# The inputs of a recurrence, prepared another way: the token shift made in a product's copies out, norms kept on 32 columns, a buffer cleared during an attention

### What does this kernel compute?

```python
def rwkv7_branch(pr, mu, w0, w2, a0, a2, g2, k_k, k_a, r_k, ln_w, ln_b):
    prev = jnp.pad(pr[:, :-1], ((0, 0), (1, 0), (0, 0)))
    xs = pr + (prev - pr) * mu                       # the token shift
    ...
    r, k, v, xw, xa, xg = jnp.split(xs, ...)         # 512, 512, 512, 64, 64, 128 columns
    w_log = -jax.nn.softplus(-(w0 + jnp.tanh(xw) @ w2).astype(f32)) - 0.5
    decay = jnp.exp(-jnp.exp(w_log))
    a = jax.nn.sigmoid((a0 + xa @ a2).astype(f32))
    g = jax.nn.sigmoid(xg) @ g2
    kk = heads(k * k_k)                              # 8 heads of 64
    kk = kk / jnp.maximum(jnp.sqrt(jnp.sum(kk * kk, axis=-1, keepdims=True)), 1e-12)
    k_mod = k.astype(f32) * (1.0 + (a - 1.0) * k_a.astype(f32))
    r_h, k_h, v_h = heads(r), heads(k_mod), heads(v)
    y = wkv7_scan(r_h, heads(decay), k_h, kk, heads(a), v_h)
    ...
    bonus = jnp.sum(r_h * k_h * r_k.astype(f32), axis=-1, keepdims=True) * v_h
    out = (y + bonus.reshape(b, s, RWKV_WIDTH)) * g.astype(f32)
```

### What was edited?

- The shift is made as tiles leave the accumulators in `feature_phase`: ScalarE writes mu times the tile, one column to the right, to a buffer that begins with a zero, and VectorE adds it to (1 - mu) times the tile. The parameters, the low-rank weights and the table are loaded after the first weight chunk there.
- `rwkv_prepare` is written anew: low-rank products first; squares on ScalarE; their sums by head with tokens on the partitions (128x32), where root and reciprocal are taken; GpSimd spreads the reciprocal over 64 columns, and TensorE turns it back. GpSimd also takes two of the element-wise products; the constant factor of the decay goes into the exponentials' scale; ScalarE takes the gate's copies; the turning goes by pairs of heads as they come.
- The clearing is issued in the attention `a1`, which waits for it at its end. The zeros are still made in `rwkv_prepare`.

The lines of the old `rwkv_prepare` are left out of the diff; they stand above.

```diff
--- before.py
+++ after.py
-def attention_phase(nc, name, tab, jobs):
+def attention_phase(nc, name, tab, jobs, clear):
...
+        @block.sync
+        def _(sp):
+            clear.write(sp)
+            clear.end(sp)
...
-def feature_phase(nc, name, hT, W, jobs, RAW=2):
+def feature_phase(nc, name, hT, W, jobs, RAW=2, shift=None):
...
+        if shift:
+            older = [s.sb(f"older{i}", [P, SEQ + 1]) for i in range(2)]
+            keep = s.sb("keep", [P, len(jobs)])
+            zeroed, kept, old_done = (s.sem(k) for k in ("zeroed", "kept", "old"))
...
+                if shift and c == 1:
+                    shift["load"](sp)
...
+            def older_part(c):
+                for i, (m, _, n, _, _) in enumerate(jobs):
+                    if m // 2 == c:
+                        if i == 0:
+                            act.wait_ge(zeroed, 2)
+                            act.wait_ge(shift["came"], shift["loads"])
+                        act.wait_ge(mm_done, i + 1)
+                        if i >= 2:
+                            act.wait_ge(ev, i - 1)
+                        act.activation(older[i % 2][:, 1:n + 1], banks[i % BANKS][:, 0:n], ACT.Copy, scale=shift["mu"](i)
+                                       ).then_inc(old_done, 1)
...
+                if shift and c >= 1:
+                    older_part(c - 1)
+            if shift:
+                older_part(chunks[-1])
...
+                    elif m // 2 == c and shift:
+                        if i == 0:
+                            v.wait_ge(shift["came"], shift["loads"])
+                            v.tensor_scalar(keep[:, :], shift["rows"], -1.0, 1.0, ALU.mult, ALU.add).then_inc(kept, 1)
+                            v.wait_ge(kept, 1)
+                        v.wait_ge(old_done, i + 1)
+                        v.scalar_tensor_tensor(out=dst, in0=banks[i % BANKS][:, 0:n], scalar=keep[:, i:i + 1],
+                                               in1=older[i % 2][:, 0:n], op0=ALU.mult, op1=ALU.add).then_inc(ev, 1)
...
+class RwkvTables:
...
+    def load(self, sp):
+        A = self.A
+        sp.dma_start(self.par[:, 0:14], A["rwkv_mu"].rearrange("(m p) -> p m", p=P)).then_inc(self.par_in, 16)
+        for o, n in ((self.W0, "rwkv_w0"), (self.A0, "rwkv_a0"), (self.KK, "rwkv_k_k"), (self.KA, "rwkv_k_a"),
+                     (self.RK, "rwkv_r_k")):
+            sp.dma_start(self.par[:, o:o + 4], A[n].rearrange("(m p) -> p m", p=P)).then_inc(self.par_in, 16)
+        sp.dma_start(self.w2[0:64, :], A["rwkv_w2"]).then_inc(self.w_in, 16)
+        sp.dma_start(self.w2[64:128, :], A["rwkv_a2"]).then_inc(self.w_in, 16)
+        sp.dma_start(self.g2[:, :], A["rwkv_g2"]).then_inc(self.w_in, 16)
+        sp.dma_start(self.rtab[:, :], A["rwkv_table"]).then_inc(self.w_in, 16)
...
+def rwkv_prepare(nc, tab, rt, clear, pr, KR, BT, KDT, Vt, KDt, Bt, PC, bonus, gate):
...
+        moves = ([("v", i) for i in range(NPR)] + [(k, i) for i in range(NPR) for k in ("kd", "b")])
         @block.scalar
         def _(act):
             act.activation(pr[0:64, 12, :], pr[0:64, 12, :], ACT.Tanh).then_inc(low_done, 1)
             act.activation(pr[:, 13, :], pr[:, 13, :], ACT.Sigmoid).then_inc(low_done, 1)
+            for i in range(NPR):
+                act.activation(KDT[:, i, :], pr[:, 4 + i, :], ACT.Square, scale=col(KK + i)).then_inc(sq_done, 1)
             for i in range(NPR):
                 act.wait_ge(lora_mm, 2 * i + 1)
                 act.activation(ld[:, i, :], psA[(2 * i) % 4][:, :], ACT.Sigmoid, bias=col(W0 + i)).then_inc(lora_ev, 1)
                 act.wait_ge(lora_mm, 2 * i + 2)
                 act.activation(a[:, i, :], psA[(2 * i + 1) % 4][:, :], ACT.Sigmoid, bias=col(A0 + i)).then_inc(lora_ev, 1)
+            act.wait_ge(ss_mm, 1)
+            act.activation(st[:, 0, :], psB[:, 0:NT * 8], ACT.Sqrt).then_inc(root_done, 1)
+            def move(n):
+                kind, i = moves[n]
+                dst = dict(v=Vt, kd=KDt, b=Bt)[kind]
+                act.wait_ge(t_done, n + 1)
+                act.activation(dst[:, :, i * P:(i + 1) * P], psT[n % 2][:, :].rearrange("p (t d) -> p t d", t=NT), ACT.Copy,
+                               scale=(-1.0 if kind == "b" else 1.0)).then_inc(t_ev, 1)
             for i in range(NPR):
+                act.wait_ge(before_done, i + 1)
+                act.activation(KR[:, i, 1, :], cs[:, i, :], ACT.Exp, scale=-E05)
+                act.activation(KR[:, i, 0, :], ld[:, i, :], ACT.Exp, scale=-E05)
+                act.activation(BT[:, i, :], cs[:, i, :], ACT.Exp, scale=E05).then_inc(exps_done, 1)
+            act.wait_ge(exps_done, NPR)
+            for i in range(NPR):
+                act.activation(PC[:, i, :], KR[:, i, 1, :].rearrange("p (c t) -> p c t", t=CH)[:, :, CH - 1], ACT.Copy
+                               ).then_inc(pc_done, 1)
+            for i in range(NPR):
+                act.wait_ge(g_mm, i + 1)
+                act.activation(gate[:, i, :], psG[:, :], ACT.Copy).then_inc(g_ev, 1)
+                move(i)
+            for n in range(NPR, len(moves)):
+                move(n)
+        @block.gpsimd
+        def _(pool):
+            def before(i):
+                pool.wait_ge(scan_done, i + 1)
+                pool.tensor_tensor(ld[:, i, :], cs[:, i, :], ld[:, i, :], ALU.subtract).then_inc(before_done, 1)
+            for i in range(2):
+                before(i)
+            pool.wait_ge(inv_done, 1)
+            for t in range(NT):
+                pool.tensor_copy(wide[:, t, :, :], st[:, 2, 8 * t:8 * t + 8].unsqueeze(2).to_broadcast([P, 8, HD])
+                                 ).then_inc(wide_done, 1)
+            for i in range(2, NPR):
+                before(i)
+            for i in range(NPR):
+                pool.wait_ge(kn_done, i + 1)
+                pool.wait_ge(a_done, i + 1)
+                pool.tensor_tensor(a[:, i, :], a[:, i, :], kk[:, i, :], ALU.mult).then_inc(ak_done, 1)
+        @block.vector
+        def _(v):
+            link = Chain(v, v_own)
+            clear.zero(v)
+            v.wait_ge(rt.w_in, 64)
+            link(v.tensor_scalar(rt.par[:, KEEP:KEEP + 4], rt.par[:, KA:KA + 4], -1.0, 1.0, ALU.mult, ALU.add))
+            for i in range(NPR):
+                v.tensor_scalar(kk[:, i, :], pr[:, 4 + i, :], col(KK + i), None, ALU.mult).then_inc(v_own, 1)
+                link.n += 1
+            for i in range(NPR):
+                v.wait_ge(lora_ev, 2 * i + 1)
+                v.tensor_tensor_scan(cs[:, i, :], rtab[:, R_SCAN:R_SCAN + SEQ], ld[:, i, :], 0.0, ALU.mult, ALU.add
+                                     ).then_inc(scan_done, 1)
+            v.wait_ge(root_done, 1)
+            link(v.tensor_scalar(st[:, 1, :], st[:, 0, :], 1e-12, None, ALU.max))
+            v.reciprocal(st[:, 2, :], st[:, 1, :]).then_inc(inv_done, 1)
+            for i in range(NPR):
+                k, r = pr[:, 4 + i, :], pr[:, i, :]
+                v.wait_ge(lora_ev, 2 * i + 2)
+                if i >= 2:
+                    v.wait_ge(bon_mm, i - 1)
+                link(v.tensor_scalar(prod[i % 2][:, :], a[:, i, :], 1.0, col(KA + i), ALU.subtract, ALU.mult))
+                v.scalar_tensor_tensor(out=k, in0=prod[i % 2][:, :], scalar=1.0, in1=k, op0=ALU.add, op1=ALU.mult
+                                       ).then_inc(a_done, 1)
+                v.wait_ge(a_done, i + 1)
+                v.scalar_tensor_tensor(out=prod[i % 2][:, :], in0=r, scalar=col(RK + i), in1=k, op0=ALU.mult, op1=ALU.mult
+                                       ).then_inc(prod_done, 1)
+            for i in range(NPR):
+                k, r = pr[:, 4 + i, :], pr[:, i, :]
+                v.wait_ge(rn_done, i + 1)
+                v.tensor_tensor(kk[:, i, :], kk[:, i, :], psA[i][:, :], ALU.mult).then_inc(kn_done, 1)
+                v.wait_ge(exps_done, i + 1)
+                v.tensor_tensor(KDT[:, i, :], BT[:, i, :], k, ALU.mult).then_inc(kd_done, 1)
+                v.wait_ge(pc_done, i + 1)
+                v.tensor_tensor(KR[:, i, 1, :], KR[:, i, 1, :], r, ALU.mult).then_inc(v_own, 1)
+                link.n += 1
+                v.wait_ge(kn_done, i + 1)
+                v.tensor_tensor(KR[:, i, 0, :], KR[:, i, 0, :], kk[:, i, :], ALU.mult).then_inc(v_own, 1)
+                link.n += 1
+                v.wait_ge(ak_done, i + 1)
+                v.wait_ge(kd_done, i + 1)
+                v.tensor_tensor(BT[:, i, :], BT[:, i, :], a[:, i, :], ALU.mult).then_inc(b_done, 1)
+            v.wait_ge(bon_mm, NPR)
+            v.tensor_copy(bonus[:, :], psB[:, 0:NT * 8]).then_inc(v_own, 1)
         @block.tensor
         def _(pe):
+            def lora(n):
+                i, half = divmod(n, 2)
+                rows = slice(64 * half, 64 * half + 64)
+                pe.matmul(psA[n % 4][:, :], rt.w2[rows, i * P:(i + 1) * P], pr[rows, 12, :], start=True, stop=True
+                          ).then_inc(lora_mm, 1)
+            def by_head(i, src):
                 for t in range(NT):
```

(155 more changed lines are left out.)

### Where does the old version spend its time?

One profiled execution on the slowest core, in us unless ns is written; L12 is line 12 of the kernel. 1 busy time (PEld: TensorE's weight loads), 2 busy tenths in 40 slices (PEclk: granted clock), 3 DMA queues, 4 the chain that ended last, 5 costly groups with the idle time before them and its releaser, 6 DMA issues. The chain is left out here.

```text
span 3888.3 us, 49974 instructions
## 1 busy us (share of the span) xinstructions
PE 3197.4 (82%) x18644; PEld 2588.6 (67%) x18644; DVE 2558.4 (66%) x2920; ACT 1901.4 (49%) x2115; POOL 545.6 (14%) x419
## 2 busy tenths in 40 slices
PE   7376977779999986665877999993888869999994
PEld 5265844668888865452666888883676657888883
DVE  3644345549999974436447999995413548999984
ACT  2221223227777753202514777773313717777762
POOL 0020000002222210000101222221002302222210
PEclk9688987879999997886977999996988979999997
DMA  3701331239999963424135999995411238999992
GB/s 108 270 2 43 93 136 66 79 122 357 370 373 374 365 239 106 175 73 167 50 126 198 372 378 378 382 369 193 149 37 26 54 121 331 373 364 367 363 347 109
DMA packets 228243, 836.39 MB, mean 215 GB/s; under 512 B 70374, under 2 KB 93286, under 8 KB 147452
## 3 DMA queue, kind: packets, MB, share of 16 engines
q1 hardware_dynamic: 196268, 789.89, 55.2%
q0 software_dynamic: 31680, 43.92, 3.2%
q10 hardware_dynamic: 144, 0.52, 0.0%
HBM read 820.26 MB, written 85.43 MB: 233 GB/s over the span
## 5 line engine op out<-in xcount | busy, mean ns | idle before, releaser
L178 DVE TENSOR_TENSOR f3e_w_lo<-f_raw,f3e_w_hi 128x2048 fp32r<-128x2048 f32 x198 | 446.3, 2285 | 6.3 <-ACT f3e_w_hi L173 6.3
L178 DVE TENSOR_TENSOR f2e_w_lo<-f_raw,f2e_w_hi 128x2048 fp32r<-128x2048 f32 x192 | 433.4, 2285 | 5.6 <-ACT f2e_w_hi L173 5.5
L178 DVE TENSOR_TENSOR f1e_w_lo<-f_raw,f1e_w_hi 128x2048 fp32r<-128x2048 f32 x192 | 432.9, 2284 | 6.0 <-ACT f1e_w_hi L173 6.0
L173 ACT ACTIVATE f3e_w_hi<-f_raw 128x2048 fp32r<-128x2048 f32 x198 | 370.9, 1910 | 0.2 <-issue 0.2
L173 ACT ACTIVATE f1e_w_hi<-f_raw 128x2048 fp32r<-128x2048 f32 x192 | 359.9, 1910 | 0.0
L173 ACT ACTIVATE f2e_w_hi<-f_raw 128x2048 fp32r<-128x2048 f32 x192 | 359.7, 1908 | 0.0
L184 PE MATMUL l_psum_acc<-l_w_hi,m_hT_hi 128*128 128x512 f32 x288 | 115.9, 402 | 33.5 <-DVE l_w_lo L178 33.5
L178 DVE TENSOR_TENSOR l_w_lo<-l_raw,l_w_hi 128x512 fp32r<-128x512 f32 x70 | 48.4, 692 | 120.6 <-ACT l_w_hi L173 120.6
L1909 POOL DMA_INDIRECT ybuf<-f3e_y,f_dst x32 | 70.1, 2190 | 341.4 <-DVE f3e_y L2115 341.4
L1909 POOL DMA_INDIRECT ybuf<-f2e_y,f_dst x32 | 67.9, 2120 | 341.4 <-DVE f2e_y L2115 341.4
L1909 POOL DMA_INDIRECT ybuf<-f1e_y,f_dst x32 | 67.9, 2123 | 339.2 <-DVE f1e_y L2115 339.2
(11 more groups left out here) (804 smaller groups left out, 9004.8 us busy)
## 6 DMA issues: line engine op xcount, KB each, us to landing
f_raw<-in_moe_w_dram SPq DMA_DIRECT2D x390, 1024.0 KB, 7.5
f_raw<-in_w_gate_dram SPq DMA_DIRECT2D x64, 1024.0 KB, 7.9
f_raw<-in_w_up_dram SPq DMA_DIRECT2D x64, 1024.0 KB, 7.4
f_raw<-in_w_down_dram SPq DMA_DIRECT2D x64, 1024.0 KB, 6.8
ybuf<-m_zeros SPq DMA_DIRECT2D x11, 2048.0 KB, 18.8
h_adaw<-in_ada_w_dram SPq DMA_DIRECT2D x16, 1024.0 KB, 7.0
he_adaw<-in_ada_w_dram SPq DMA_DIRECT2D x16, 1024.0 KB, 5.8
l_raw<-in_w_in_dram SPq DMA_DIRECT2D x56, 256.0 KB, 2.7
```

The costliest lines, as they stand in the source:

```text
L173: return act.activation(dst, src, ACT.Copy)
L178: return v.tensor_tensor(dst, src, hi.bitcast(F32), ALU.subtract)
```

### How long did it take before?

| | us |
|---|---|
| median of three runs (lowest, highest) | 3890.79 (3884.72, 3893.08) |
| the profiled execution's own time | 3890.4 |
| its span in the profile | 3888.3 |

### Faster or slower?

The edit saved 1.4% of the run time.

The changed kernel takes 3835.06 us (median of four runs, 3833.19 to 3837.71), the kernel before 3890.18 us beside it (four runs): a ratio of 0.986, with a 95% interval of 0.9843 to 0.9878. That is 55.1 us less; 3841 us were forecast, in a range of 3828 to 3856.

A forecast was written before the change was run, and what follows sets the result against it. The prediction took VectorE to bound the rewritten stage, in a serial kernel. Its sum was 3890.8 - 52 + 1 + 1 + 1 = 3842 us; it predicted 3841 us, between 3828 and 3856, with a 0.96 chance of faster.

The forecast's parts named there:

- The size of the new stage: Rewritten prepare stage before the chunks: about 56 us, with block entry, where 108 stood, 52 us less.
- TensorE ending last: In the new prepare stage TensorE was expected to finish last, with VectorE ending its factors earlier, at about 42.
- tables and low-rank products: TensorE's first work in the new prepare stage, estimated at 12 us.
- the norms' sums by head: TensorE's sums in the new prepare stage: 7.5 us over four pairs, at 1.87 us for four such matmuls.
- root, spreading and turning back: Term of the new prepare stage, after the sums by head: 10 us.
- the bonus sums: TensorE's sums in the new prepare stage, after root, spreading and turning back: 7.5 us again.
- turnings and gate products: End of the new prepare stage: ten turnings of 1.4 to 1.8 us and three gate products, 17 to 20 us.
- VectorE's own estimate: In the new prepare stage VectorE was to end its factors at about 42 us, earlier than TensorE.
- the last copy: Dense product, with the shift now beside it: only its last copy grows, by about 1 us.
- late weights: Dense product: the ten small loads may hold the second weight chunk for 1 to 3 us; 1 in the sum.
- it just covers the clearing: The attention, 72 us with idle queues, was to just cover the clearing of some 71 us.
- the tail of 0 to 2 us: Allowance of 0 to 2 us at the attention's end for the clearing moved there; 1 in the sum.

### Why the prediction came out right in total, and where its steps missed

**The main cause.** The stage that prepares the recurrence's inputs, from the last matmul of the dense product to the first of the chunks (the next stage, which reads them), went from 110.1 to 47.3 us, because VectorE, which bounds it, was busy 36.1 us in it instead of 80.2 and idle 10.9 instead of 29.3. This was forecast, and two parts of it are shown by themselves: with the token shift put back alone on VectorE the stage was 63.7 us (16.4 more), with the norms' roots and reciprocals put back alone on 128x512 it was 57.5 (10.2 more). VectorE's busy time rose by 20.9 and 13.0 us in these two, 33.9 of the 44.1 us that it lost. The norms' part shows in the stage alone: that kernel's time rose by 3.8 us, with runs on both sides of the changed kernel's.

The other part of the 62.8 us, some 36 by subtraction if the parts just add up, is the order and the smaller moves together: 11.2 us of waits for roots and 5.6 for parameters are gone, gate copies, squares and subtractions left VectorE, and the turning, which followed VectorE's last gate copy (begun 8.5 us before the chunks), overlaps its work. These weren't undone one by one. Of the waits for roots it is the order that removed them: with the wide norms put back VectorE waited for none.

**The clearing is a condition, not a neutral move.** The clearing of the experts' buffer was moved from this stage into a later attention, and the prediction only asked what it would cost there. That it holds up a short stage was not in its sum. With the clearing left in the stage the changed kernel took 3855.7 us instead of 3835.1: the engines were done after 48 us, but stood 21 us until SyncE, which issues the transfers, had issued the last one. In the old stage of 110 us SyncE was done at 184.4, long before the end at 221.5, and moving the clearing alone in the old kernel gave 3889.7 us against 3890.0. So 20.7 of the 55.1 us exist only because both were changed. That the clearing's traffic had slowed the old stage is refuted: that stage took 110.1 us with the queues at a share of 0.70 and 110.8 us at 0.06, with VectorE busy 80.2 and 80.3 us, and in the new stage VectorE was busy 36.1 us at either 0.93 or 0; the work there took 1.4 us longer at 0.93, 1.0 of it in matmuls at a lower granted clock. The Trainium skill, "SBUF — State Buffer", section "SBUF: two separate sides", says that engine ports and DMA ports don't contend; these numbers agree.

**The size of the new stage.** Forecast were 56 us where 108 stood, with TensorE ending last and VectorE's last factor done at 42. Counted from the end of the product's last copy, 45.4 us passed where 109.0 had. The step that missed is that TensorE ends last. Most of TensorE's terms came out shorter: tables and low-rank products took 10.5 us (12 forecast), the norms' sums by head 3.7 (7.5), root, spreading and turning back 7.9 (10), the bonus sums 6.9 with a wait of 1.3 in them (7.5), turnings and gate products 15.7 (17 to 20). The worst priced were the norms' sums: 1.87 us for each pair of heads, taken from the old stage at a granted clock of 0.50, against 0.93 us at 1.00 in the new one, where TensorE had been busy without a break for the 6.2 us before them. VectorE ended last: its last factor began at 159.21 us, TensorE waited 2.23 us for it, and only one turning of 1.11 us and its copy followed. VectorE's own estimate was about 1.3 us short (43.3 us from the end of that copy); four products that ran beside GpSimd took 1.07 us longer each than alone.

**The product.** Forecast were 1 us for the last copy and 1 for late weights. The last copy cost 0.8 us, but the product's last matmul came 3.3 us later. TensorE was hardly kept waiting by the ten small loads: from 34 to 48 us it was busy 13.98 of 14, and 13.61 in the run told below, with one tile widened. Its matmuls took 0.232 instead of 0.226 us, since the new parameter tile of 152 bytes a partition had shifted the tiles behind it; with this tile widened to 256 bytes they took 0.225, and the last one began at 111.9 instead of 114.7 us, 0.4 of it by an earlier start. Over the product's 336 matmuls the slower pace makes 2.2 of the 3.3 us, an estimate from the 271 and 279 matmuls in 63 us of the changed kernel and of the one before. The rest goes with the granted clock from 34 to 48 us, 0.81 instead of 0.89, which makes 1.1 us of these 14. The clock does not follow the shift there: it was 0.79 in the old kernel with the clearing moved and 0.90 with the tile widened. The shift itself, on ScalarE and VectorE beside the product, cost TensorE nothing: without it the pace was the same.

**The attention.** The forecast that it just covers the clearing held. The clearing's transfers run from 559.7 to about 630, with a DMA share of 0.88 from 628 to 630 and 0.07 from 630 to 634, and the last value product began at 631.5. The attention, to the start of the work behind it, took 74.0 us instead of 72.6; but it took 73 to 74 in the other variants of the changed kernel, 72.9 in the one that has no clearing in it, so the tail of 0 to 2 us that was allowed is not shown.

**What the total leaves open.** Stage and product give 59.5 us, the medians 55.1. Code that is the same in all but for the clearing, from the chunks' first matmul to the last expert's gate product, took 3604.4 us before, 3608.2 after, and 3596.8 to 3614.6 in the variants. The forecast of 3841 was thus near in part by luck: from the end of the product's last copy the stage was 11.6 us better than forecast, the product with its last copy 2.1 us worse, and 4.4 us were lost behind the stage where 1 was allowed. No run assigns these to the change.

### What carries over to other kernels?

In a stage that all engines leave together, the issuing engine's list counts as work: here the clearing cost nothing in a stage of 110 us and 21 us in one of 47, as it took 64 us to issue. So look at background transfers again each time their stage gets shorter. Take a per-row scalar's root and reciprocal before it is spread, and fold element-wise work into copies beside a full TensorE. Price TensorE's work in a rewritten stage at both clock levels, since the level can change with the rewriting: the same kind of sums ran at 0.50 before and at 1.00 after.

### What did the runs show of the hardware that was not expected?

- VectorE and GpSimd held each other up. In the changed kernel GpSimd's product ran from 144.25 to 145.90 us, and VectorE's product of two tiles, begun at 144.68, lasted to 146.44: 1.75 us where the same operation takes 0.68 with GpSimd still. Handing a product of 0.68 us to GpSimd cost VectorE 1.07 us; taking it back shortened the stage by 1.7 us. GpSimd's product took longer too, 1.65 us, where 24 of its products of the same shape in a later stage took 1.27 on average; VectorE's operation before, begun at 144.08, ran until 144.77. The Trainium skill, "SBUF — State Buffer", section "Who interferes with whom", says that a VectorE instruction with two inputs in SBUF contends with a GpSimd instruction that reads SBUF, and that the second blocks until the first ends; the timeline agrees:

```profile
144.25 1.65 POOL L1220 TENSOR_TENSOR rr_a<-rr_a,rr_kk 128x512 f32<-128x512 f32 x1 [5.68 <-DVE rr_kk L1253]
```

```profile
144.08 0.69 DVE L1255 TENSOR_TENSOR m_KDT<-m_BT,m_pr 128x512 f32<-128x512 f32 x1
144.68 1.76 DVE L1257 TENSOR_TENSOR m_KR<-m_KR,m_pr 128x512 f32<-128x512 f32 x1
146.37 0.68 DVE L1260 TENSOR_TENSOR m_KR<-m_KR,rr_kk 128x512 f32<-128x512 f32 x1
```

- A tile's place matters to matmul speed: 0.232 against 0.225 us for a 128x512 matmul at a granted clock of 1.00, by whether a tile of 152 or of 256 bytes stands ahead of the product's tiles. Which operand does it wasn't tried.
- With the clearing left in the new stage, SyncE needed 49.25 us to issue 11 transfers of 2048 KB and 14.67 us for two of 960 KB. In the kernel before, the first two of the 11 were issued in 1.37 us, and the fourth to the seventh began 5.4 us apart, which is 2.1 MB at 388 GB/s, about what the queues moved at the same time (375 to 388). So SyncE got a few transfers ahead, 18.8 us at the median from issue to landing, and then went at the pace of the queues.
